# Index queries projected first, three tiles' selections beside later projections, and an attention of all C tiles and then all D tiles

## The chip, the cores and the metric

The kernel is one program on one core of a Trainium2 chip. The core has engines with a queue of their own each: TensorE (PE in the profile; PEld are its weight loads), VectorE (DVE), ScalarE (ACT), GpSimd (POOL), and SyncE (SP), which starts DMA transfers. They wait for one another by semaphores. The metric is the device time of one execution in microseconds (us); lower is better.

## The reference

One inference step of a hybrid encoder with two layers, for 1024 prompt tokens and 64 sample tokens that have a cache of 2048 past ones. The layer that matters here is the second ("odd") one. It projects the normalised input to nine groups of columns and runs two mixers: C, differential attention (4 heads of two score maps each), and D, attention of 8 heads in which an indexer selects, for each query, the 256 keys with the highest index score.

```python
def diff_attention(q, k, v, q_pos, lam, subln_g, lam_init):
    ...
        s = jnp.einsum('bqhmd,bshmd->bhmqs', qb, k).astype(jnp.float32) * HEAD_DIM ** -0.5
        ...
        s = s - slopes[None, :, None, None, None] * dist
        allowed = (k_pos[None, :] // CHUNK) <= (pb[:, None] // CHUNK)
        p = jax.nn.softmax(jnp.where(allowed, s, -jnp.inf), axis=-1)
        attn = p[:, :, 0] - lam * p[:, :, 1]
        return jnp.einsum('bhqs,bshe->bqhe', attn.astype(v.dtype), v)
...
def dsa_attention(q, k, v, q_idx, k_idx, w_idx, q_pos):
    ...
        score = jnp.einsum('bqhd,bsd->bqhs', qib, k_idx).astype(jnp.float32) * IDX_DIM ** -0.5
        index = jnp.einsum('bqhs,bqh->bqs', jax.nn.relu(score), wb.astype(jnp.float32)) * IDX_HEADS ** -0.5
        allowed = (k_pos[None, :] // CHUNK) <= (pb[:, None] // CHUNK)
        index = jnp.where(allowed[None], index, -jnp.inf)
        top_val, top_idx = lax.top_k(index, n_sel)
        ks = gather(k, top_idx)
        vs = gather(v, top_idx)
        ...
        s = s - slopes[None, None, :, :, None] * dist[:, :, None, None, :]
        s = jnp.where(jnp.isfinite(top_val)[:, :, None, None, :], s, -jnp.inf)
        p = jax.nn.softmax(s, axis=-1)
        o = jnp.einsum('bqkgs,bqskd->bqkgd', p.astype(v.dtype), vs)
```

Queries with at most 256 keys (the tiles 0 and 1 of 128 queries) need no selection. n_sel is 256; kernel and reference differ in form only: the kernel scores all keys and masks those that were not selected.

## The kernel before, in words

Activations lie transposed: 128 columns of a projection on the partitions, 1092 columns for the tokens (1024 prompt, 64 sample) along the row, in three blocks of 364.

**The projection** (`project_odd`) goes through 23 weight tiles, given by the list `ODD_TILES`: index keys `idx`, then `ck`, `dk`, `cv`, `dv` (keys and values of C and D), `cq`, `iq` (the index queries, four tiles), `dq`. For each tile SyncE loads the weights, VectorE splits them into two parts (L225, L227), TensorE multiplies them with the input (L241, "ring") and ScalarE copies the result from PSUM into the array `p` (L643). Keys and values are outputs too, as rows: two tiles later TensorE transposes them in three groups in the middle of its matmuls (L610), VectorE moves them from PSUM one iteration later (L657 to L669) and SyncE stores them (L565). Two buffers take these rows in turn.

**The attention** (`odd_attention`) works on query tiles of 128: C0 to C7, D0 to D7, and the sample's one of 64 for each mixer. A tile has four rounds, i = 0 to 3, and a round has two halves h, on TensorE: the scores of the next round's half (L2128 keys, L2132 distance bias, L2135 the penalty of D, L2137 corner of the mask), the transposes of the probabilities (L2154), the value product (L2170). VectorE takes the maximum of a half's scores (L2245) and normalises the outputs (L2257 to L2277), ScalarE takes the exponentials (L2228) and moves the transposes from PSUM (L2237). The last round of a tile issues the first scores of the next tile of the same *run*; at the end of a run and at the start of the next nothing overlaps.

**The selection** of query tile t (2 to 7, and the sample) has three parts. An *index stage*, `index_tensor` (L2340), `index_scalar` (L2365) and `index_vector` (L2374, L2378), makes the index scores in pieces of one head and one block of up to 512 keys; for this ScalarE first copies the index queries into a padded array (L2358, L2359). Then come 32 *steps* of a bitwise search for the 256th largest score, `select`: each counts over all keys how many are above a bound (`count_above`, L2402) and adjusts the bound in two operations on one column (L2418, L2419), each waiting for the one before. Last, `make_penalty` (L2425 to L2436) writes a mask that the scores of D add. All steps and penalties are VectorE's.

The order is the list `runs`: first C0, D0, C1 without selection; then, for each t from 2 to 7, the penalty of tile t-1, the index stage of tile t, and a run of D(t-1) and C(t), with four steps of tile t in each of its eight rounds; then the sample's index stage and a run of D7 with four steps of the sample's 2112 keys a round, the sample's C with the other sixteen, its penalty and its D. In a round the steps stand on VectorE as follows (`body`, `first = EACH * ...`, EACH being 4): the maximum of this round's second half, all steps but the last ("early"), the maximum of the next round's first half, the normalisation, the last step ("late"), and then the maximum of the next round's second half.

Of the kernel before, what the change touches and what calls it, by code (L numbers as in the profile page):

```python
# [10 lines left out]
I32 = mybir.dt.int32  # L11
# [475 lines left out]
def tile_of(p, tile):  # L487
    if isinstance(tile, int):
# [10 lines left out]
ODD_TURNED = [u for u, (name, _, _) in enumerate(ODD_TILES) if name in ("idx", "ck", "dk", "cv", "dv")]  # L499


def project_odd(m, norm):
# [21 lines left out]
    staged = [p[:, 14 + i, 0:512].rearrange("p (t c) -> p t c", t=4) for i in range(2)]  # L524
# [23 lines left out]
    with nc.Block() as block:  # L548

        @block.sync  # L550
        def _(sp):
# [24 lines left out]
            for u in range(tiles):  # L576
                ring.load(sp, 0, u, True, lambda slot: loads(u, slot))
# [19 lines left out]
        def _(pe):  # L597
            norm.tensor(pe)

            def turn(u, g):  # L600
                name, _, tile = ODD_TILES[u]
                n = group_at(u, g)
                if n >= 2:
                    pe.wait_ge(rows, n - 1)
                pe.wait_ge(ring.freed, ring.tiles + u + 1)
# [9 lines left out]
            for u in range(tiles):  # L615
# [14 lines left out]
        def _(act):  # L630
# [3 lines left out]
            for u in range(tiles):  # L634
                name, _, tile = ODD_TILES[u]
                if name == "cv" and tile == 8:
                    act.wait_ge(kept, 16)
                if name == "iq":
                    act.wait_ge(turned, group_at(ODD_TURNED[-1], 2) + 1)
                    for i in range(2):  # L640
                        act.wait_ge(stored[i], 16 * len(keys) * len(groups) // 2)
                act.wait_ge(ring.used, ring.pieces + u + 1)
                nc.scalar.activation(blocks(p[:, tile, :]), linear_out(m, u % 2), ACT.Copy).then_inc(ring.freed, 1)  # L643

        @block.vector
        def _(dve):
# [29 lines left out]
            for u in range(1, tiles):  # L676
                ring.split(dve, 0, 0, u, True)
                if u == 2:
# [5 lines left out]
                    dve.wait_ge(kept, 16)  # L684
                if u - 3 in ODD_TURNED:
                    for g in range(len(groups)):
                        move(u - 3, g)

# [1238 lines left out]
def odd_attention(m):  # L1927
# [9 lines left out]
    def narrow(n, dt):  # L1937
        return room(n // 2).bitcast(dt)

    q = room(256).rearrange("p (h q) -> p h q", h=2)  # L1940
    q_s = room(128)
    queries_room = room(1536)
# [859 lines left out]
```

## Time and profile before

| | |
|---|---|
| time, median of three runs | 3979.64 us (3976.7 to 3984.44) |
| profiled execution | 3979.64 us, its span 3977.9 us |
| TensorE busy, of the span | 3470.6 us, 87% |
| VectorE busy | 1891.7 us, 48% |
| ScalarE busy | 890.2 us, 22% |
| attention of the prompt tiles, 2106.1 to 2804.3 | 698.2 us |

Busy times are sums of what ran on an engine; matmuls are pipelined, so a busy TensorE is not one at its peak. An idle time counts only where the idle engine is the one that the end of the work waits for. The *granted clock* is the share of TensorE's full clock of 2.4 GHz that the chip allowed in a stretch: 1.00 is that level, 0.50 the lower one of 1.2 GHz, and values between them are a stretch with both.

### The profile page before, as it was taken

The page shows a single profiled execution, that of the slowest core. Times are in us where ns is not written, and L with a number is a line of the kernel's source. Part 1 is how long each engine was busy: PE and PEld are TensorE (multiplying, and loading weights), DVE is VectorE, ACT ScalarE, POOL GpSimd, SP SyncE. Part 2 cuts the span into 40 slices and gives each one's busy share as a digit, 9 for nine tenths or more (in the row PEclk, how much of TensorE's full clock was granted, in tenths as well). Part 3 has the DMA queues.
Part 4 walks back from the last instruction along what each step waited for, and adds up shares of the span by engine and source line. Part 5 has one row for each costly group of instructions (what it writes and reads, how often), then busy time and mean ns, then how long its engine had stood idle before and what let it go on. Part 6 is the DMA issues. An engine that isn't in the chain of part 4 may idle for free. (4 is left out here: it accounts for less than half of the span.)

```text
span 3977.9 us, 61276 instructions
## 1 busy us (share of the span) xinstructions
PE 3470.6 (87%) x26603; PEld 3170.4 (80%) x26603; DVE 1891.7 (48%) x3150; ACT 890.2 (22%) x1666; POOL 110.1 (3%) x52
## 2 busy tenths in 40 slices
PE   8978589878999999989996777787767899999996
PEld 8977279868999999988994445555546799999996
DVE  3415866545423232344213788888746522322245
ACT  1016311121201010102004444554331210101011
POOL 0020000002000000020000000000001100000001
PEclk9989589979999999999996788998878899999998
DMA  3110000021111111113210000002301111111111
GB/s 108 48 49 12 6 4 4 6 73 38 38 43 48 43 43 43 48 38 100 82 27 18 1 1 1 1 1 53 97 13 43 32 43 45 46 43 43 44 48 45
DMA packets 245986, 151.04 MB, mean 38 GB/s; under 512 B 33830, under 2 KB 240187, under 8 KB 244955
## 3 DMA queue, kind: packets, MB, share of 16 engines
q1 hardware_dynamic: 244760, 146.92, 12.5%
q8 instruction: 216, 3.54, 0.4%
q14 instruction: 48, 0.39, 0.0%
q10 hardware_dynamic: 962, 0.20, 0.0%
HBM read 127.08 MB, written 19.79 MB: 37 GB/s over the span
## 5 line engine op out<-in xcount | busy, mean ns | idle before, releaser
L241 PE MATMUL psum<-rounded,rounded 128*128 128x364 f32 x13464 | 2273.4, 331 | 62.4 <-DVE rounded L322 31.4
L241 PEld LDWEIGHTS psum<-rounded,rounded 128*128 128x128 f32 x13464 | 2257.4, 189 | 72.3 <-issue 56.2
L785 ACT ACTIVATE arena<-psum 128x1092 f32<-128x1092 f32 x64 | 69.4, 1084 | 1194.4 <-PE psum L241 1194.4
L799 DVE CAST rounded<-arena 128x1092 fp32r<-128x1092 f32 x64 | 46.7, 729 | 529.5 <-ACT arena L788 529.5
L1586 PE MATMUL psum<-arena 64*64 64x64 f32 x8160 | 256.8, 220 | 23.9 <-POOL arena L1770 12.5
L227 DVE TENSOR_TENSOR rounded<-arena,rounded 128x1024 fp32r<-128x1024 f32 x187 | 274.4, 1467 | 6.5
L1586 PEld LDWEIGHTS psum<-arena 64*64 64x64 f32 x8160 | 246.2, 136 | 35.4 <-DVE arena L1723 18.4
L2402 DVE TENSOR_SCALAR_CACHE_REDUCE arena<-arena 128x384 f16<-128x384 f32 (+6 forms) x231 | 265.5, 1149 | 4.3
L2170 PE MATMUL psum<-arena 128*128 128x128 f32 (+2 forms) x1424 | 217.9, 302 | 51.6 <-ACT arena L2237 49.0
L2170 PEld LDWEIGHTS psum<-arena 128*128 128x128 f32 (+1 forms) x1424 | 194.4, 211 | 76.1 <-issue 42.8
L225 DVE CAST rounded<-arena 128x1024 fp32r<-128x1024 f32 x187 | 131.0, 701 | 248.8 <-PE psum L241 238.4
L812 DVE TENSOR_TENSOR arena<-arena,psum 128x1092 f32<-128x1092 f32 x48 | 62.0, 1293 | 369.2 <-PE psum L241 369.2
L2154 PE MATMUL psum<-arena 128*128 128x128 f32 (+1 forms) x712 | 127.0, 309 | 66.3 <-ACT arena L2228 65.1
L2128 PE MATMUL psum<-arena 64*128 64x512 f32 (+5 forms) x464 | 135.0, 622 | 53.2 <-ACT arena L2214 20.5
L2245 DVE TENSOR_REDUCE arena<-psum 128x1 f32<-128x128 f32 (+8 forms) x136 | 115.2, 851 | 138.0 <-PE psum L2137 83.5
L2228 ACT ACTIVATE arena<-psum,arena 128x128 f32<-128x128 f32 (+8 forms) x136 | 110.9, 815 | 253.0 <-DVE arena L2245 252.8
L2154 PEld LDWEIGHTS psum<-arena 128*128 128x128 f32 (+1 forms) x712 | 89.7, 157 | 84.5 <-ACT arena L2228 82.3
L2128 PEld LDWEIGHTS psum<-arena 64*128 64x128 f32 (+1 forms) x464 | 57.8, 229 | 109.4 <-issue 92.0
L2237 ACT ACTIVATE arena<-psum 128x512 f32<-128x512 f32 (+3 forms) x240 | 107.9, 480 | 89.5 <-PE psum L2154 87.7
L352 ACT ACTIVATE arena<-arena 128x1092 f32<-128x1092 f32 x32 | 35.8, 1120 | 358.7 <-DVE arena L693 184.1
L1417 PE MATMUL psum<-arena 64*128 64x364 f32 (+1 forms) x96 | 53.6, 749 | 51.4 <-ACT arena L1446 18.7
L2340 PE MATMUL psum<-arena 128*128 128x512 f32 (+2 forms) x200 | 86.5, 597 | 12.7 <-ACT arena L2359 11.0
(246 smaller groups left out, 2586.0 us busy)
## 6 DMA issues: line engine op xcount, KB each, us to landing
arena<-in_w_ff_up SPq DMA_DIRECT2D x128, 256.0 KB, 3.1
arena<-in_w_ff_down SPq DMA_DIRECT2D x128, 256.0 KB, 3.0
arena<-in_w_in_odd SPq DMA_DIRECT2D x44, 256.0 KB, 3.2
arena<-in_w_in_even SPq DMA_DIRECT2D x40, 256.0 KB, 3.4
arena<-x_kept SPq DMA_DIRECT2D x2, 4368.0 KB, 13.4
x_kept<-x_joined SPq DMA_DIRECT2D x1, 4368.0 KB, 12.4
x_kept<-arena SPq DMA_DIRECT2D x1, 4368.0 KB, 12.5
arena<-in_x_prompt SPq DMA_DIRECT2D x8, 512.0 KB, 7.0
```

The lines of the kernel that those rows point to most:

```text
L225: nc.vector.tensor_copy(rounded(m, high), low).then_inc(self.weights_high, 1)
L227: nc.vector.tensor_tensor(rounded(m, low), low, rounded(m, high), ALU.subtract).then_inc(self.weights_split, 1)
L241: last = nc.tensor.matmul(m.ps[:, out:out + TB], rounded(m, w)[:, k, :], rounded(m, x(k))[:, b * TB:(b + 1) * TB], start=(k == 0 and n == ...
L1586: last = nc.tensor.matmul(out[o:o + 64, h, :], tile(lhsT, t)[o:o + 64, h, :], tile(rhs, t)[o:o + 64, h, :], start=(i == 0), stop=(i == len ...
L2128: nc.tensor.matmul(out(h, b, n), lhsT, keys[rows, b:b + n], start=True, stop=False)
L2154: last = nc.tensor.transpose(bank(m, bank_of(t, local, i))[0:k, (kt - a) * 128:(kt - a) * 128 + 128], probs_of(t, i)[:, h * TP + kt * 128: ...
L2170: last = nc.tensor.matmul(bank(m, OUT_BANK)[:, at:at + width], pt[0:k, h * 8 + kt, :], v, start=(kt == 0), stop=(kt == t.groups[-1][1] - 1))
L2228: nc.scalar.activation(probs_of(t, i)[:, h * TP:h * TP + t.nk], m.ps[:, h * 1024:h * 1024 + t.nk], ACT.Exp, bias=low[:, h:h + 1], accum_ou ...
L2237: last = nc.scalar.activation(pt[:, h * 8 + a:h * 8 + full, :], src[:, 0:full - a, :], ACT.Copy)
L2245: nc.vector.tensor_reduce(low[:, h:h + 1], m.ps[:, h * 1024:h * 1024 + t.nk], AX.X, ALU.max, negate=True)\
L2340: nc.tensor.matmul(bank(m, c % 4)[:, 0:n], queries_i[:, s, :], keys[:, b:b + n], start=True, stop=True).then_inc(index_made, 1)
L2402: tested_by(dve, nc.vector.tensor_scalar(ranks_of(t), index[:, 0:t.nk], than, 0.0, op, ALU.add, accum_out=counted))
```

## The change

The index queries `iq` are projected right after the index keys, followed by `cq` 1 to 3, the keys, the values, `cq` 0 and `dq`. With that the projection has what the index scores of tiles 2, 3 and 4 need by its tile 6. A new class `Selection` holds the index scores, steps and penalty, and is called from both functions:

- In the projection, TensorE makes the index pieces of tiles 2 and 3 (16) between the matmuls of weight tile 6, and those of tile 4 (16) in tile 7, two ahead of each of the eight blocks of the contraction, straight from `p` (the padded copy and ScalarE's copies are gone, but for the sample). ScalarE applies relu, VectorE adds the heads one iteration later.
- VectorE does the 32 steps of tile 2 in its iterations for the weight tiles 8 to 12, those of tile 3 in 13 to 17 and those of tile 4 in 18 to 22, six or seven an iteration, a third of them ahead of each of the three moves, and the penalty at the end of iterations 12, 17 and 22.
- The attention has runs of C tiles alone and one of all D tiles: the index stage of tile 5 with C0, C1, C2; that of tile 6 with C3, C4; that of tile 7 with C5, C6, C7; the sample's with D0 to D7. Each run spreads the 32 steps of its tile evenly over its rounds: two or three of tile 5 or 7, four of tile 6, one of the sample's. The sample's C has none.
- Penalties have rooms of their own; the search keeps its bound as two 16-bit halves to which it adds, where it was an xor on 32 bits; buffers are elsewhere.

```diff
-ODD_TILES = ([("idx", 2816, 17)] + [("ck", 512 + 128 * a, 4 + a) for a in range(4)] + [("dk", 2048, 16)]
-             + [("cv", 1024 + 128 * a, 8 + a) for a in range(4)] + [("dv", 2176, 12)]
-             + [("cq", 128 * a, a) for a in range(4)] + [("iq", 2304 + 128 * a, 12 + a) for a in range(4)]
-             + [("dq", 64 * a, 8 + a) for a in range(4)])
+ODD_TILES = ([("idx", 2816, 17)] + [("iq", 2304 + 128 * a, 12 + a) for a in range(4)]
+             + [("cq", 128 * a, a) for a in (1, 2, 3)] + [("ck", 512 + 128 * a, 4 + a) for a in range(4)]
+             + [("dk", 2048, 16), ("dv", 2176, 0)] + [("cv", 1024 + 128 * a, 8 + a) for a in range(4)]
+             + [("cq", 0, 0)] + [("dq", 64 * a, 8 + a) for a in range(4)])
...
+EARLY = (2, 3, 4)
+STEPS = 32
...
+    def score(self, pe, t, c, out):
+        s, b, n = t.pieces[c]
+        rows = slice(64 * (s // 4), 64 * (s // 4) + 64)
+        return self.nc.tensor.matmul(out[:, 0:n], self.m.p[rows, 12 + s % 4, t.cols], self.m.p[rows, 17, b:b + n],
+                                     start=True, stop=True)
...
+    def step(self, dve, t, n):
+        nc, sign = self.nc, self.sign
+        if n == 0:
+            self.count(dve, t, 0.0, ALU.is_ge)
+            self.after(dve, nc.vector.tensor_scalar(sign, self.counted, TOPK - 0.5, None, ALU.is_ge))
+            nc.vector.tensor_scalar(self.wanted, sign, 2.0 * TOPK - 1 - t.nk, t.nk - TOPK + 1.0, ALU.mult, ALU.add)
+            nc.vector.memset(self.bound, 2.0)
+            self.after(dve, nc.vector.tensor_scalar(sign, sign, 2.0, -1.0, ALU.mult, ALU.add))
+            self.after(dve, nc.vector.tensor_scalar(t.index, t.index, sign, None, ALU.mult))
+            return
+        bit = 1 << (31 - n)
+        unit, half, part = ((float(bit), float(bit >> 1), self.bound_low) if n > 15 else
+                            (float(bit >> 16), float(bit >> 17), self.bound_high))
+        self.count(dve, t, self.bound, ALU.is_ge)
+        if n == 15:
+            nc.vector.memset(self.bound_low, 1 << 15)
+        self.after(dve, nc.vector.tensor_scalar(self.too_high, self.counted, self.wanted, -unit, ALU.is_lt, ALU.mult))
+        self.after(dve, nc.vector.scalar_tensor_tensor(out=part, in0=self.too_high, scalar=half, in1=part,
+                                                       op0=ALU.add, op1=ALU.add))
...
+    scored = {6: early[0:2], 7: early[2:3]}
+    def pieces_in(u):
+        return [(t, c) for t in scored.get(u, ()) for c in range(len(t.pieces))]
+    def steps_in(u):
+        if not 8 <= u < 23:
+            return None, (), False
+        t, r = early[(u - 8) // 5], (u - 8) % 5
+        return t, range(STEPS * r // 5, STEPS * (r + 1) // 5), r == 4
...
+                pieces = pieces_in(u)
+                if u == min(scored):
+                    pe.wait_ge(doubled, 16)
+                    pe.wait_ge(rows, group_at(0, 2) + 1)
...
+                    for t, c in pieces[2 * k:2 * k + 2]:
+                        if t.base + c >= 2:
+                            pe.wait_ge(sel.relu, t.base + c - 1)
+                        sel.score(pe, t, c, bank(m, 3 + 4 * (c % 2))).then_inc(sel.made, 1)
...
+                for t, c in pieces_in(u + 1):
+                    _, _, n = t.pieces[c]
+                    act.wait_ge(sel.made, t.base + c + 1)
+                    if t.base + c >= 4:
+                        act.wait_ge(sel.read, t.base + c - 3)
+                    nc.scalar.activation(relu[:, (t.base + c) % 4, 0:n], bank(m, 3 + 4 * (c % 2))[:, 0:n], ACT.Relu)\
+                        .then_inc(sel.relu, 1)
...
+                for t, c in pieces_in(u - 1):
+                    s, _, _ = t.pieces[c]
+                    head = 2 * (s % 4) + s // 4
+                    sel.add_piece(dve, t, c, relu[:, (t.base + c) % 4], m.wn[:, t.qt, head:head + 1])
+                    if c + 1 == len(t.pieces):
+                        sel.close_corner(dve, t)
+                t, steps, last = steps_in(u)
+                for g in range(len(groups)):
+                    for n in steps[len(steps) * g // 3:len(steps) * (g + 1) // 3]:
+                        sel.step(dve, t, n)
+                    if u - 3 in ODD_TURNED:
                         move(u - 3, g)
+                if last:
+                    sel.make_penalty(dve, t)
...
-    runs = [(None, [queries(0, "C"), queries(0, "D"), queries(1, "C")])]
-    for qt in range(2, NQ + 1):
+        for c, (b, n) in enumerate(t.blocks):
+            dve.wait_ge(summed, c + 1)
+            nc.vector.tensor_copy(index[:, b:b + n], m.ps[:, b:b + n]).then_inc(joined, 1)
+        dve.wait_ge(joined, len(t.blocks))
+    runs, made = [], None
+    for qt, run in ((5, "C0 C1 C2"), (6, "C3 C4"), (7, "C5 C6 C7"), (NQ, "D0 D1 D2 D3 D4 D5 D6 D7")):
         if qt == NQ:
             cache_index = ("I", 0, count_on("turned", 4))
         t = index_tile(qt)
-        run = [queries(qt - 1, "D")]
-        if qt < NQ:
-            run.append(queries(qt, "C"))
-            run[1].topk = t
-        run[0].topk = t
+        t.previous, made = made, t
+        run = [queries(int(name[1]), name[0]) for name in run.split()]
+        for n, x in enumerate(run):
+            x.topk, x.turn, x.turns = t, 4 * n, 4 * len(run)
         runs.append((t, run))
...
-                    first = EACH * (i + (4 if t.kind == "C" else 0))
-                    steps = range(first, first + (EACH if t.topk else 0))
+                    steps = range(STEPS * (t.turn + i) // t.turns, STEPS * (t.turn + i + 1) // t.turns) if t.topk else ()
                     early = steps[:-1] if len(t.f.units) > 1 else steps[:2]
                     for h in t.f.units[1:]:
                         maximum(dve, t, i, h)
                     if t.sample and after:
                         maximum(dve, *after, 0)
-                    select(dve, t.topk, early)
+                    for n in early:
+                        sel.step(dve, t.topk, n)
                     if after and not t.sample:
                         maximum(dve, *after, 0)
                     normalise(dve, t, i)
-                    select(dve, t.topk, steps[len(early):])
+                    for n in steps[len(early):]:
+                        sel.step(dve, t.topk, n)
                 for t in each_round(dve, run, body):
...
```

In the attention, VectorE's queue shows what stands in a round. The next rows are a round of D6 before, from the maximum of a next first half (L2245) over the normalisation (L2257 to L2269) and one step of tile 7 (L2402, L2418, L2419; 1024 keys) to the maximum of the second half, and then the first early steps of the round behind it.

```order
L2245 TENSOR_REDUCE arena<-psum 128x1
L2257 RECIPROCAL arena<-arena 128x2
L2261 MEMSET arena 128x1
L2269 TENSOR_SCALAR arena<-psum,arena 128x64 x2
L2402 TENSOR_SCALAR arena<-arena 128x1024
L2418 TENSOR_SCALAR arena<-arena 128x1
L2419 SCALAR_TENSOR_TENSOR arena<-arena 128x1
L2245 TENSOR_REDUCE arena<-psum 128x1
L2402 TENSOR_SCALAR arena<-arena 128x1024
L2418 TENSOR_SCALAR arena<-arena 128x1
L2419 SCALAR_TENSOR_TENSOR arena<-arena 128x1
```

After, a round of the D run has two maxima in a row (L2392), the normalisation (L2404 to L2416) and one step of the sample's tile (L562, L581, L582; 2112 keys).

```order
L2392 TENSOR_REDUCE arena<-psum 128x1 x2
L2404 RECIPROCAL arena<-arena 128x2
L2408 MEMSET arena 128x1
L2416 TENSOR_SCALAR arena<-psum,arena 128x64 x2
L562 TENSOR_SCALAR arena<-arena 128x2112
L581 TENSOR_SCALAR arena<-arena 128x1
L582 SCALAR_TENSOR_TENSOR arena<-arena 128x1
L2392 TENSOR_REDUCE arena<-psum 128x1 x2
```

The early steps between two maxima are gone, and the one step stands in the place of the late step, with 2112 keys where it had 1024.

In the projection, an iteration of VectorE before consists of the split of the next weights (L225, L227) and the moves of transposed rows (L669).

```order
L225 CAST rounded_1024_13773<-arena 128x1024
L227 TENSOR_TENSOR rounded_1024_13769<-arena,rounded_1024_13773 128x1024
L669 COPY arena<-psum 128x512 x2
L669 COPY arena<-psum 64x128
```

After, steps of tile 2 (L562, L581, L582; 384 keys) stand ahead of each of its moves (L827); these are the rows of iteration 12 up to its first move, and its last step and move with the start of the penalty behind them.

```order
L225 CAST rounded_1024_13773<-arena 128x1024
L227 TENSOR_TENSOR rounded_1024_13769<-arena,rounded_1024_13773 128x1024
L562 TENSOR_SCALAR arena<-arena 128x384
L581 TENSOR_SCALAR arena<-arena 128x1
L582 SCALAR_TENSOR_TENSOR arena<-arena 128x1
L562 TENSOR_SCALAR arena<-arena 128x384
L581 TENSOR_SCALAR arena<-arena 128x1
L582 SCALAR_TENSOR_TENSOR arena<-arena 128x1
L827 COPY arena<-psum 128x512
...
L582 SCALAR_TENSOR_TENSOR arena<-arena 128x1
L827 COPY arena<-psum 64x128
L588 TENSOR_SCALAR arena<-arena 128x384
```

On TensorE two index pieces (L533) now stand ahead of the matmuls (L241) of each block of the contraction in weight tile 6.

```order
L533 MATMUL psum<-arena 128x384 x2
L241 MATMUL psum<-rounded_1092_9279,rounded_1024_13928 128x364 x3
L241 MATMUL psum<-rounded_1092_10372,rounded_1024_13773 128x364 x3
L241 MATMUL psum<-rounded_1092_9279,rounded_1024_13773 128x364 x3
L533 MATMUL psum<-arena 128x384 x2
```

They were a stage of the attention, ahead of the runs of D1, D2 and D3.

## Rows read from the trace of the kernel before

**Rows 1.** Page, section 1: busy time of each engine.

```profile
PE 3470.6 (87%) x26603; PEld 3170.4 (80%) x26603; DVE 1891.7 (48%) x3150; ACT 890.2 (22%) x1666; POOL 110.1 (3%) x52
```

**Rows 2.** Windows, the attention: from:to, us, busy by engine, granted clock, DMA share, GB/s.

```profile
2106.10:2804.30 698.20, 536.43 (x2798) 357.10 (x2798) 539.32 (x1411) 336.67 (x838) 0.00 (x0) 0.84 0.03 8
```

**Rows 3.** Timeline, a round of C7: start, duration, engine, line, tile.

```profile
2682.50 2.00 PE L2170 MATMUL psum<-arena 128*128 128x128 f32 x16
...
2685.27 1.27 DVE L2402 TENSOR_SCALAR_CACHE_REDUCE arena<-arena 128x1024 f16<-128x1024 f32 x1
...
2687.03 1.23 DVE L2245 TENSOR_REDUCE arena<-psum 128x1 f32<-128x1024 f32 x1
...
2689.55 1.09 PE L2154 MATMUL psum<-arena 128*128 128x128 f32 x8 [1.09 <-ACT arena L2228]
...
2690.57 1.99 PE L2128 MATMUL psum<-arena 64*128 64x512 f32 x8
...
2693.48 2.00 PE L2170 MATMUL psum<-arena 128*128 128x128 f32 x16
```

**Rows 4.** Windows, the rounds of C3.

```profile
2365.50:2399.00 33.50, 24.58 (x167) 19.09 (x167) 29.35 (x88) 16.27 (x43) 0.00 (x0) 0.94 0.00 1
```

**Rows 5.** Timeline, two steps over the sample's 2112 keys in succession.

```profile
2783.12 2.41 DVE L2402 TENSOR_SCALAR_CACHE_REDUCE arena<-arena 128x2112 f16<-128x2112 f32 x1
...
2786.02 2.41 DVE L2402 TENSOR_SCALAR_CACHE_REDUCE arena<-arena 128x2112 f16<-128x2112 f32 x1
```

**Rows 6.** Windows, the index stages of tiles 2, 3 and 4.

```profile
2166.20:2178.60 12.40, 8.51 (x22) 4.59 (x22) 4.86 (x9) 6.97 (x15) 0.00 (x0) 0.72 0.00 0
2235.70:2249.40 13.70, 9.71 (x22) 4.33 (x22) 11.04 (x24) 7.82 (x15) 0.00 (x0) 0.78 0.00 1
2310.60:2326.50 15.90, 11.95 (x40) 6.36 (x40) 13.91 (x32) 9.17 (x23) 0.00 (x0) 0.89 0.00 1
```

**Rows 7.** Timeline: tile 2's penalty, first and last; projection, a move and a copy-out.

```profile
2236.61 0.42 DVE L2425 TENSOR_SCALAR arena<-arena 128x384 f32<-128x384 f32 x1
...
2240.96 0.26 DVE L2436 TENSOR_SCALAR arena<-arena 128x384 bf16<-128x384 f16 x1
...
1912.96 0.28 DVE L669 COPY arena<-psum 64x128 f32<-64x128 f32 x1 [9.59 <-DMA out_d_k_p<-arena]
...
1985.31 1.08 ACT L643 ACTIVATE arena<-psum 128x1092 f32<-128x1092 f32 x1 [10.91 <-PE psum L241]
```

**Rows 8.** Windows: the run of D5 and C6, two D5 rounds, two C6 rounds.

```profile
2512.80:2594.00 81.20, 64.59 (x444) 47.22 (x444) 69.42 (x176) 40.25 (x93) 0.00 (x0) 0.98 0.00 1
2527.28:2546.12 18.84, 14.89 (x107) 11.05 (x106) 16.90 (x44) 9.85 (x24) 0.00 (x0) 1.00 0.00 1
2566.99:2586.88 19.89, 15.90 (x113) 11.63 (x112) 18.19 (x45) 10.22 (x22) 0.00 (x0) 1.00 0.00 1
```

**Rows 9.** Windows, a round of C0.

```profile
2114.28:2118.58 4.30, 3.36 (x14) 2.25 (x14) 1.47 (x8) 2.55 (x11) 0.00 (x0) 0.50 0.02 4
```

**Rows 10.** Windows, the rounds of D7.

```profile
2743.80:2804.30 60.50, 49.91 (x264) 37.59 (x264) 55.31 (x90) 22.37 (x44) 0.00 (x0) 0.78 0.00 1
```

**Rows 11.** Windows, a round of D6.

```profile
2633.90:2644.42 10.52, 8.40 (x60) 6.01 (x59) 9.25 (x22) 5.35 (x12) 0.00 (x0) 1.00 0.01 2
```

**Rows 12.** Windows, two rounds of D2.

```profile
2258.90:2265.50 6.60, 4.27 (x28) 2.75 (x28) 6.07 (x23) 3.41 (x10) 0.00 (x0) 1.00 0.00 0
2265.50:2274.00 8.50, 7.72 (x34) 5.46 (x34) 6.06 (x23) 3.52 (x10) 0.00 (x0) 0.60 0.01 2
```

**Rows 13.** Timeline, the sample: last transposes of C, start of the penalty, first D scores.

```profile
2882.07 1.97 PE L2295 MATMUL psum<-arena 128*128 128x64 f32 x8 [6.72 <-DVE arena L2269]
...
2887.72 1.32 DVE L2425 TENSOR_SCALAR arena<-arena 128x2112 f32<-128x2112 f32 x1
...
2904.29 1.19 PE L2128 MATMUL psum<-arena 128*128 128x512 f32 x1 [17.07 <-DVE arena L2436]
```

More of the change, by code:

```diff
@@ L10 @@
 BF16 = mybir.dt.bfloat16
-I32 = mybir.dt.int32
+U16 = mybir.dt.uint16
 ALU = mybir.AluOpType
@@ L502, in project_odd, with extent @@
+class Queries:
+    pass
+def extent(t, qt):
+    t.qt, t.sample = qt, qt == NQ
+    t.n = TS if t.sample else 128
+    t.cols = slice(qt * 128, qt * 128 + t.n)
+    t.nk = LS if t.sample else (qt + 1) * 128
+    t.blocks = [(b, min(512, t.nk - b)) for b in range(0, t.nk, 512)]
+    return t
 def project_odd(m, norm):
@@ L574, in store_values @@
                         .then_inc(values_stored, 16)
-            for u in range(tiles):
-                ring.load(sp, 0, u, True, lambda slot: loads(u, slot))
+            for u in range(tiles + 1):
+                if u < tiles:
+                    ring.load(sp, 0, u, True, lambda slot: loads(u, slot))
                 if u == 3:
@@ L604, in turn @@
                     pe.wait_ge(rows, n - 1)
+                if u == ODD_TURNED[1]:
+                    pe.wait_ge(sel.relu, early[-1].base + len(early[-1].pieces))
                 pe.wait_ge(ring.freed, ring.tiles + u + 1)
@@ L635, in _ @@
                 name, _, tile = ODD_TILES[u]
-                if name == "cv" and tile == 8:
+                if name == "iq" and tile == 12:
                     act.wait_ge(kept, 16)
[L638 to L641, printed above, removed]
+                if name == "cq" and tile == 0:
+                    act.wait_ge(turned, group_at([n for n, _, _ in ODD_TILES].index("dv"), 2) + 1)
+                if name == "dq":
+                    act.wait_ge(turned, group_at(ODD_TURNED[tile - 12], 2) + 1)
                 act.wait_ge(ring.used, ring.pieces + u + 1)
                 nc.scalar.activation(blocks(p[:, tile, :]), linear_out(m, u % 2), ACT.Copy).then_inc(ring.freed, 1)
+                for t, c in pieces_in(u + 1):
[5 more added lines that the diff above has]
+                        .then_inc(sel.relu, 1)
         @block.vector
@@ L1949, in odd_attention @@
     both = room(128)
-    w_s = room(4)
-    distP, distS = narrow(TP, F16), narrow(LS, F16)
-    slopes = narrow(256, F16).rearrange("p (h c) -> p h c", h=2)
+    distS = narrow(LS, F16)
     ident16, corner16 = narrow(128, BF16), narrow(128, BF16)
-    penalty = narrow(LS, BF16)
+    late = narrow(768 + 896 + 1024, BF16)
+    penalties = {**m.penalties, 5: late[:, 0:768], 6: late[:, 768:1664], 7: late[:, 1664:2688], NQ: late[:, 0:LS]}
     masks = CONST["strict"][0]
@@ L1957, in odd_attention @@
     p = m.p
-    spare = room(4 * T)
-    index = room(2 * T)
+    index = room(LS)
     second = m.arena[:, m.x_at:m.x_at + 8 * T]
@@ L1970, in odd_attention @@
     total = small[:, 32:48].rearrange("p (s c) -> p s c", s=2)
-    counted, sign, wanted, bound = (small[:, n:n + 1] for n in range(52, 56))
-    bound_bits, too_high = bound.bitcast(I32), small[:, 56:57].bitcast(I32)
+    sel = m.selection
+    sel.columns(small[:, 52:57])
+    selected, index_relu, index_made, index_read = sel.selected, sel.relu, sel.made, sel.read
     PT_BANK, TURN_BANK, OUT_BANK = 5, 4, 7
@@ L2035, in _ @@
             nc.vector.tensor_copy(distS, probs).then_inc(free, 1)
-    class Queries:
-        pass
-    counts = {"turned": 0, "index": 0, "out": 0, "tested": 0}
+    counts = {"turned": 0, "out": 0}
     def count_on(name, n):
@@ L2077, in index_tile @@
     def index_tile(qt):
-        t = extent(Queries(), qt)
-        heads = 4 if t.sample else 8
-        t.pieces = [(s, b, n) for s in range(heads) for b, n in t.blocks]
-        t.base = count_on("index", len(t.pieces))
-        t.number = qt - 2
-        return t
-    def ranks_of(t):
-        return (queries_room if t.sample else spare)[:, 0:LS // 2].bitcast(F16)[:, 0:t.nk]
+        return sel.tile(extent(Queries(), qt), index, ranks_s if qt == NQ else spare[:, 0:512], penalties[qt])
     def flat(ap):
@@ L2134, in scores @@
                 if t.penal:
-                    last = nc.tensor.matmul(out(h, b, n), ident16, penalty[:, b:b + n], start=False, stop=not edge)
+                    last = nc.tensor.matmul(out(h, b, n), ident16, penalties[t.qt][:, b:b + n], start=False, stop=not edge)
                 if edge:
```

188 lines of the change are left out of this document (94 added, 94 removed).

## The prediction

> **What bounds the kernel now.** I read the page first, then windows of the stretch that the change touches, then single rounds of it on the timeline. The page [rows 1] gives TensorE 87% of the span, VectorE 48%, ScalarE 22%: a mean over stages that differ. The odd layer's attention is the stretch from 2106.1 to 2804.3, 698.2 us [rows 2]; there VectorE is busy 539.3 (77%) and TensorE 536.4 at a mean granted clock of 0.84. Neither is full, so the bound has to be read from a round.
>
> [Rows 3] are one round of tile C7, from the start of one value product (L2170) at 2682.50 to the start of the same product a round later at 2693.48: 10.98. In order: value product 2.00, normalise to 2685.27 (0.77), one selection step to 2687.03 (1.76), the maximum of the second half and its exponential, whose transposes start at 2689.55 (2.52 after the step's end), the next scores at 2690.57 (1.02 later), the next value product 2.91 after that. The parts add up to 10.98, so this is a closed chain, and of the four selection steps of the round only the last, "late" one is a link of it. The other three stand between two maxima, while TensorE and ScalarE work. A round's period is therefore a base, plus its late step. Where it is short and the four steps big, VectorE is full instead: the stage of C3 has VectorE busy 29.35 of 33.50 [rows 4].
>
> The price of a step: over 1024 keys 1.76 [rows 3], over 2112 keys 2.90 from one start to the next [rows 5]. That is 0.00105 us a key: 384 keys 1.10, 512 1.23, 640 1.36, 768 1.49, 896 1.63.
>
> **The change, term by term.** Before, the run of D(t-1) and C(t) carries four steps of tile t in each round, and an index stage precedes it. After, tiles 2 to 4 are selected in the projection, the C tiles run beside the steps of tiles 5 to 7, and each of the 32 D rounds carries one step of the sample's 2112 keys. That one step is the last of its round, hence the late one.
>
> (a) Index stages removed: tiles 2, 3 and 4 took 12.40, 13.70 and 15.90 [rows 6], and tile 4's penalty, which stood in tile 5's stage, goes as well. Tile 2's ran from 2236.61 to 2241.22, 4.6 [rows 7]; tile 4's, with two thirds more keys, I put at 6. Together **-48**. The setup before them, the stages of tiles 5 to 7 and the sample's stay.
>
> (b) Fewer runs. Each run has a start and an end in which nothing overlaps. That of D5 and C6 is 81.20; two D5 rounds are 18.84 and two C6 rounds 19.89, so eight rounds make 77.5 and the rest is 3.7 [rows 8]. Four runs fewer: **-16** (bounds -12 and -20).
>
> (c) The C tiles, four rounds each. C0 had no step (period 4.30, [rows 9]) and gets late ones of 768 keys: +6. C1 likewise; with three steps in some rounds VectorE is nearly full: +7. C2's late step goes from 384 to 768 keys, +1.6. C3 and C4 are or become full of steps, so all four count: from 512 to 896 keys 4 x 4 x 0.40 = +6.4; C4, from 640 keys and with some slack left, +4.3. C5 +1.1, C6 +0.5, C7 nothing. **+27**.
>
> (d) The D tiles: the late step becomes 2.90. D0 +2.90 a round, D1 +1.79, D2 +1.66, D3 +1.53, D4 +1.40, D5 +1.26, D6 +1.13: 46.6 over their 28 rounds. The early steps that go gain nothing, as they lay beside TensorE. D7 gains: it took 60.50 with four steps of 2112 keys in each round and VectorE busy 55.31 [rows 10]. Its base follows from D5 and D6: 9.42 - 1.63 = 7.79 [rows 8] and 10.52 - 1.76 = 8.76 [rows 11], so 9.73, and with one step 12.63; four rounds and 2.5 of ends make 53, -7.7. Together **+39**.
>
> (e) The clock. Two D2 rounds with the same work took 6.60 at a granted clock of 1.00 and 8.50 at 0.60 [rows 12], and the difference is TensorE's: 4.27 busy against 7.72. In the first, TensorE was busy 65%. Rounds that grow by 1.5 while TensorE's work stays have it idle for more: D2 would fall to 52%, and I take all its rounds as slow, two more than now (+4), D3 the same (+4), D4 to D6 one or two rounds between them (+4), C1, C3 and C4 +2: **+14**. This is my choice. The bounds: no lower clock anywhere in the attention would give back about 1.9 for each of some 20 rounds and more, -30; the lower level all through the D tiles would be +35.
>
> A rule of the Trainium skill speaks for the same side: "TensorE: Matmul & The Clock Gate", section HAM oscillation, says that gaps of TensorE between bursts of matmuls let its clock be lowered again and again. By it the D tiles, with a longer gap in each round, would come near the upper bound of this term; the two D2 rounds agree in kind.
>
> (f) The projection. 16 pieces of tiles 2 and 3 go into weight tile 6 and 16 of tile 4 into tile 7. The eight passes of 512 columns that take 1.99 [rows 3] are four fp32 matmuls of two passes, 0.50 each; by columns the pieces come to 8 x (384 + 512 + 640) / 512 x 0.50 = 12. Pieces over rows 0 to 63 alternate with pieces over rows 64 to 127; if two such ran side by side it would be 6, which no row here shows, so I take 12. A projection tile is 11.99 (10.91 + 1.08, [rows 7]) and VectorE is mostly idle in it, so 6 or 7 steps of 384 to 640 keys fit. But the penalties of tiles 2 to 4 (4.6 to 6) stand at the end of an iteration, and the moves of turned rows to which TensorE's transposes are tied already wait 9.59 for a store [rows 7] and end well into the next tile; behind a penalty they come late twice, for some 3 each: +6. **+18**, bounds +6 (pieces at the lower price, no stall) and +35 (each of the 15 iterations late by one step more).
>
> (g) The end of the sample. Before, the last steps hold up the normalisation and the penalty until 2887.72, while the outputs' last transposes are at 2882.07; the sample's D scores begin at 2904.29 [rows 13]. After, sample C has no steps, so the penalty of the same length starts some 11.7 earlier (four steps): **-12** (bounds -6, -14).
>
> The sum is -48 - 16 + 27 + 39 + 14 + 18 - 12 = **+22**. The profiled execution took 3979.64, its span 3977.9 and 1.74 around it; it is the median itself. That gives **4002**. About 0.2%, 8 us, is what can be told from no change.
>
> **The rivals.** *VectorE is the bound, and all that it sheds comes off (faster).* Tiles 2 to 4 take 32 steps each and a penalty: 32 x (1.10 + 1.23 + 1.36) + 16 = 134 out of the attention, -100 net of (f) and some ends: 3880. For it: 77% busy over the stretch and 29.35 of 33.50 in C3. Against it: the closed chain of C7 at a full clock, and that the D rounds have room for early steps without growing. It decides if D4 to D6 rounds shorten although their late step grows. Chance 0.04. The Trainium skill, "Perfetto Trace Analysis", section Optimization Strategy, holds that interleaving stages with different limiting engines may bring time; putting selection beside the projection is that, and by it the result would lie here.
>
> *The clock holds (faster).* With fewer index stages, where the granted clock was 0.72 to 0.89 [rows 6], TensorE stays at the upper level in C0 to C4 and in D1 to D4, and (e) turns from +14 to -25: 4002 - 39 = 3963. For it: C stages stand together, and clock 1.00 shows where rounds follow one another. Against it: C0 shows 0.50 [rows 9] with 3.36 of 4.30 busy. It decides at a granted clock above 0.95 over the attention. Chance 0.15.
>
> *The parts cancel (same).* No clock loss beyond that of before and the pieces at the lower price: 4002 - 14 - 6 = 3982. Chance 0.22.
>
> *VectorE becomes the bound of the projection (slower).* If each of 15 iterations with 6.4 steps runs past its tile, (f) becomes +35 or more: 4019 to 4030. Against it: the idle times in [rows 7]. Chance 0.15.
>
> *The lower clock through all D tiles (slower).* (e) at +35: 4023. Chance 0.12.
>
> **How the numbers follow.** My forecast, 3990 to 4015, has 0.32; these six hold all. The likeliest gives 4002. Below 3966 lie the first rival and half of the second, about 0.11; above 4032 lie parts of the last two, about 0.08: the range is 3966 to 4032. Faster by over 8 us: 0.04 + 0.15 and a little of the cancelling case, 0.22; same 0.20; slower 0.58.
>
> **What would show it.** In the profile after: index pieces between the projection's matmuls in tiles 6 and 7, both tiles longer by 12 in sum, and TensorE's transposes waiting for VectorE's move behind a penalty; C7's period unchanged near 10.98; D6 at 11.65, D7 at 12.6, D0 near 6.9; C3 near 8.8; the granted clock of D1 to D3 below 0.8; and the sample's D scores about 12 earlier after the start of sample C. The prediction is wrong if D rounds don't grow with the late step (then something other than VectorE's order closes the chain), if the clock rises over the C tiles, or if the projection's iterations are held up throughout.

## The result and the profile after

The changed kernel takes 4029.12 us (median of four, 4027.3 to 4031.22), the kernel before 3978.17 beside it: ratio 1.0126, 95% interval 1.0114 to 1.0139. It is 51 slower; 22 slower was forecast. The profiled execution took 4028.93, its span is 4027.1, 49.2 above that of before.

The page after, busy time of the engines, answers to [rows 1]: nearly the same work, in more time.

```profile
PE 3488.8 (87%) x26583; PEld 3173.5 (79%) x26603; DVE 1892.3 (47%) x3157; ACT 880.2 (22%) x1654; POOL 109.8 (3%) x51
```

Four landmarks divide the span. The attention starts at 2134.4 where it started at 2106.1: **the projection costs 28.3**. The prompt's last outputs are transposed at 2865.0, so the attention lasts 730.6 where it lasted 698.2: **+32.4**. The sample's D scores start at 2953.13, 88.1 later, where it was 100.0: **-11.9**. What follows took 1073.6 and takes 1074.0. Windows of the profile after answer to [rows 2, 3, 8]: the attention, its D stage (here and below from D0's first maximum to the start of the prompt's last transposes), one round of D5, one of C7.

```profile
2134.40:2865.00 730.60, 530.99 (x2717) 351.13 (x2734) 442.70 (x1018) 313.17 (x794) 0.00 (x0) 0.78 0.03 8
2510.25:2865.01 354.76, 255.11 (x1300) 169.95 (x1316) 153.06 (x321) 137.08 (x355) 0.00 (x0) 0.74 0.00 1
2726.63:2740.30 13.67, 10.21 (x54) 6.91 (x54) 5.22 (x10) 4.92 (x12) 0.00 (x0) 0.75 0.00 1
2437.01:2447.99 10.98, 9.05 (x64) 6.59 (x63) 6.58 (x15) 5.78 (x12) 0.00 (x0) 1.00 0.01 1
```

In the attention VectorE's busy time fell from 539 to 443 and the stretch grew: that engine is not its bound. C7's round is 10.98, as before. The round of D5 went from 9.42 at a granted clock of 1.00 to 13.67 at 0.75. The timeline of that round shows why (start, duration, engine, line):

```profile
2729.04 0.47 DVE L2416 TENSOR_SCALAR arena<-psum,arena 128x64 f32<-128x64 f32 x2 [1.25 <-PE psum L2317]
2729.43 2.40 DVE L562 TENSOR_SCALAR_CACHE_REDUCE arena<-arena 128x2112 f16<-128x2112 f32 x1
...
2732.32 0.96 DVE L2392 TENSOR_REDUCE arena<-psum 128x1 f32<-128x768 f32 x1
2733.32 0.90 ACT L2375 ACTIVATE arena<-psum,arena 128x768 f32<-128x768 f32 x1 [3.04 <-DVE arena L2392]
...
2734.36 1.54 PE L2301 MATMUL psum<-arena 128*128 128x128 f32 x6 [2.69 <-ACT arena L2375]
...
2735.84 2.93 PE L2275 MATMUL psum<-arena 64*128 64x512 f32 x8
...
2740.30 0.96 DVE L2392 TENSOR_REDUCE arena<-psum 128x1 f32<-128x768 f32 x1 [7.02 <-PE psum L2284]
```

The maximum (2732.32) waits 2.89 for the step between it and the normalisation, the exponential waits for the maximum, and TensorE idles 2.69 ahead of the transposes. Its scores then take 2.93, four passes of 512 columns and four of 256 (the row names the first form alone), where eight of 512 took 1.99 in [rows 3], and VectorE in turn waits 7.02 for them.

### The profile page after: what moved, and what is told of

Read it like the earlier page. It is cut to its first block and busy times, and to the rows that moved or that the text cites. A ratio compares the mean times of both kernels' runs of the same rounds, so it can differ in the third digit from the quotient of the medians.

```text
span 4027.1 us, 61249 instructions
## 1 busy us (share of the span) xinstructions
PE 3488.8 (87%) x26583; PEld 3173.5 (79%) x26603; DVE 1892.3 (47%) x3157; ACT 880.2 (22%) x1654; POOL 109.8 (3%) x51
## 5 line engine op out<-in xcount | busy, mean ns | idle before, releaser
L241 PE MATMUL psum<-rounded,rounded 128*128 128x364 f32 x13464 | 2279.2, 331 | 61.4 <-DVE rounded L322 30.5
L241 PEld LDWEIGHTS psum<-rounded,rounded 128*128 128x128 f32 x13464 | 2258.5, 189 | 77.4 <-issue 60.9
L227 DVE TENSOR_TENSOR rounded<-arena,rounded 128x1024 fp32r<-128x1024 f32 x187 | 276.7, 1480 | 6.5
L562 DVE TENSOR_SCALAR_CACHE_REDUCE arena<-arena 128x384 f16<-128x384 f32 (+6 forms) x231 | 265.4, 1149 | 3.6
L2392 DVE TENSOR_REDUCE arena<-psum 128x1 f32<-128x256 f32 (+8 forms) x136 | 115.5, 852 | 277.9 <-PE psum L2284 206.4
L225 DVE CAST rounded<-arena 128x1024 fp32r<-128x1024 f32 x187 | 128.5, 687 | 187.4 <-PE psum L241 177.3
L2375 ACT ACTIVATE arena<-psum,arena 128x256 f32<-128x256 f32 (+8 forms) x136 | 110.8, 815 | 334.7 <-DVE arena L2392 334.4
L2275 PE MATMUL psum<-arena 64*128 64x512 f32 (+5 forms) x464 | 154.7, 709 | 28.3 <-DVE arena L599 13.0
L363 POOL TENSOR_TENSOR arena<-arena 128x1092 f32<-128x1092 f32 x28 | 82.0, 2929 | 259.4 <-ACT arena L352 259.4
```

The source lines that it names most:

```text
L225: nc.vector.tensor_copy(rounded(m, high), low).then_inc(self.weights_high, 1)
L227: nc.vector.tensor_tensor(rounded(m, low), low, rounded(m, high), ALU.subtract).then_inc(self.weights_split, 1)
L241: last = nc.tensor.matmul(m.ps[:, out:out + TB], rounded(m, w)[:, k, :], rounded(m, x(k))[:, b * TB:(b + 1) * TB], start=(k == 0 and n == ...
L363: nc.gpsimd.tensor_tensor(m.square_sum, m.square_sum, m.squares_of[:, u % 2, :], ALU.add)\
L562: self.after(dve, self.nc.vector.tensor_scalar(t.ranks, t.index, than, 0.0, op, ALU.add, accum_out=self.counted))
L2275: nc.tensor.matmul(out(h, b, n), lhsT, keys[rows, b:b + n], start=True, stop=False)
```

## The experiments

| kernel | median us | ratio to before, 95% interval |
|---|---|---|
| after | 4029.12 | 1.0126 (1.0114 to 1.0139) |
| d_step_early | 3911.88 | 0.9824 (0.9807 to 0.984) |
| all_early | 3888.96 | 0.977 (0.9754 to 0.9786) |
| half_late | 3987.62 | 1.0017 (1.0007 to 1.0026) |
| clock_filler | 3994.68 | 1.0029 (1.0017 to 1.0041) |
| alternating_runs | 3980.8 | 1.0007 (0.9997 to 1.0017) |
| before_all_early | 3982.14 | 1.0005 (0.9996 to 1.0015) |
| alternating_early | 3891.19 | 0.9785 (0.9769 to 0.9801) |
| pairs_two_halves | 4023.58 | 1.0107 (1.009 to 1.0124) |
| early_pairs_penalty | 3879.65 | 0.9744 (0.9727 to 0.976) |

**The place of the D rounds' step.** d_step_early:

```diff
-                    early = steps[:-1] if len(t.f.units) > 1 else steps[:2]
+                    early = steps[:2] if t.sample else steps if len(steps) == 1 else steps[:-1]
```

> The kernel after the change, with the one selection step of a D round put between the maximum of the second half and the maximum of the next round's first half instead of behind the normalisation. Theory A (a late step is a link of the round's chain, and the longer gap that it leaves on TensorE lowers TensorE's granted clock): a D round loses its 2.90, except where the shadow is too short (D0 to D2 keep one or two of it), and the rounds of D4 to D7 come back to a granted clock near 1.00, so that D5's period goes from 13.68 to about 8 and the D stage, 357 now, to about 255; the whole 3925, between 3905 and 3945. Theory B (the order of the step doesn't matter: the D rounds are long because TensorE and ScalarE have no C work beside them): periods stay, 4029. Theory C (the step is on the chain but the clock has another cause): 2.9 a round at most and D5 near 10.8, 3945 or more.

Measured: 3911.9, 117 less, inside theory A's range and outside those of B and C. Its windows of the D stage, a D5 round and a D6 round:

```profile
2511.77:2751.55 239.78, 205.70 (x1317) 146.61 (x1317) 152.82 (x324) 134.11 (x355) 0.00 (x0) 0.89 0.00 1
2649.30:2657.37 8.07, 7.41 (x56) 5.58 (x56) 5.13 (x11) 4.82 (x12) 0.00 (x0) 1.00 0.00 0
2684.55:2693.50 8.95, 8.49 (x62) 6.23 (x62) 5.39 (x12) 5.29 (x12) 0.00 (x0) 1.00 0.00 0
```

The same steps, ahead of one maximum and the normalisation, take the stage from 354.8 to 239.8. 32 steps of 2.9 are 93; the other 22 go with the clock's rise from 0.74 to 0.89. The D5 round of 8.07 is within 0.3 of the base of 7.79 that the prediction worked out. The timeline shows the step (2651.95) behind the maximum that it used to hold up (2651.09):

```profile
2651.09 0.95 DVE L2392 TENSOR_REDUCE arena<-psum 128x1 f32<-128x768 f32 x1
...
2651.95 2.40 DVE L562 TENSOR_SCALAR_CACHE_REDUCE arena<-arena 128x2112 f16<-128x2112 f32 x1
...
2652.13 0.91 ACT L2375 ACTIVATE arena<-psum,arena 128x768 f32<-128x768 f32 x1
```

all_early does the same to all runs:

```diff
-                    early = steps[:-1] if len(t.f.units) > 1 else steps[:2]
+                    early = steps
```

> The kernel after the change, with every selection step of a round, in C runs too, between the maximum of the second half and the maximum of the next round's first half. Theory A: beside what d_step_early gains, the late steps of C0 to C2 (1.49) and C5 to C7 (1.76) leave their chains, up to 18 and 21; C7's period from 10.98 to about 9.3; C3 and C4, where VectorE is full with four steps, unchanged. 3890, between 3870 and 3915. Theory B: 4029.

Measured 3889.0. The D stage is unchanged from d_step_early (240.1 for 239.8). A C7 round, with two or three steps, went from 10.98 to 9.5 at the same clock. A C4 round, with four, did not change: 9.08, and 9.10 in the kernel after (the row by itself), with VectorE busy for all but 0.5 of it in both.

```profile
2485.21:2725.33 240.12, 206.25 (x1317) 146.59 (x1316) 152.79 (x324) 133.89 (x355) 0.00 (x0) 0.89 0.00 1
2425.00:2434.50 9.50, 8.86 (x64) 6.60 (x66) 6.62 (x15) 5.75 (x14) 0.00 (x0) 1.00 0.00 0
2289.57:2298.65 9.08, 5.55 (x44) 4.15 (x42) 8.55 (x23) 4.05 (x12) 0.00 (x0) 1.00 0.00 1
```

```profile
2305.15:2314.25 9.10, 6.16 (x47) 4.60 (x45) 8.58 (x23) 4.50 (x12) 0.00 (x0) 1.00 0.01 2
```

**The clock: a step of half the length, and work added to TensorE.** half_late:

```diff
-        self.count(dve, t, self.bound, ALU.is_ge)
+        if t.sample:
+            k = t.nk // 2
+            self.after(dve, nc.vector.tensor_scalar(t.ranks[:, 0:k], t.index[:, 0:k], self.bound, 0.0, ALU.is_ge,
+                                                    ALU.add, accum_out=self.counted))
+        else:
+            self.count(dve, t, self.bound, ALU.is_ge)
```

> The kernel after the change, with each step of the sample's search counting over the first 1056 of the 2112 keys only (half of the search's reads are left out), at the same place: a late step of about 1.79 instead of 2.90. Theory A: 1.1 less in each of 32 D rounds, -35, and the rounds of D5 to D7, whose late step is then as long as D6's was before (1.76, period 10.52), are back at a granted clock of 1.00: D5 9.6, D6 10.55, D7 11.5; the whole 3970. Theory C (step on the chain, clock from another cause): -35 only, 3994. Theory B: 4029.

Measured 3987.6, 42 less than the kernel after: between the forecasts of A and C. A D5 round is back at 1.00 and takes the 9.59 that base plus 1.79 gives, as A has it; the stretches of D6 and D7 came back only in part (0.88), with rounds at either level.

```profile
2691.50:2701.09 9.59, 7.66 (x56) 5.74 (x55) 4.13 (x11) 4.92 (x12) 0.00 (x0) 1.00 0.00 0
2723.40:2768.00 44.60, 37.27 (x234) 26.88 (x233) 17.57 (x40) 22.09 (x49) 0.00 (x0) 0.88 0.00 1
2771.80:2825.00 53.20, 45.09 (x281) 33.33 (x279) 20.94 (x48) 23.64 (x47) 0.00 (x0) 0.88 0.00 1
```

clock_filler leaves the late step whole, and gives TensorE work that no one reads in its gap:

```diff
+        if t.kind == "D" and not t.sample and h == 1:
+            local = groups[0][0]
+            pe.wait_ge(moved, place(t, i, local) - 1)
+            for _ in range(3):
+                nc.tensor.matmul(bank(m, bank_of(t, local, i)), m.c("ident"), p[:, 16, 0:512], start=True, stop=True)
         pe.wait_ge(t.f.E[h].sem, t.f.E[h].done(r, "exp"))
```

> The kernel after the change (late step in its place), with three extra matmuls of fp32 over 512 columns, whose result is overwritten, on TensorE in each D round, just ahead of its wait for the exponential of the second half, where it idles. Theory A (the late step and, on top of it, a lower clock that TensorE's idle time brings): work is added and the time falls. The periods come down to base plus late step at the upper level: D2 8.2, D4 9.6, D5 10.7, D6 11.65, D7 12.6, granted clock over the D stage above 0.95 where it is 0.73 now; about 45 less in 32 rounds, 3985, between 3970 and 4005. Theory C (the clock is a bystander and what is idle costs nothing): the periods stay or grow by what the fillers delay, 4029 to 4050.

Measured 3994.7, 34 less with more work. Ten executions fall into two groups, 3979.6 to 3983.8 (four, the profiled one of 3982.53 among them) and 3994.5 to 3995.8 (six); what sets them apart is not seen from one profile, and the windows here are of the first group. The D stage, 38 shorter than in the kernel after, and a D5 round:

```profile
2506.31:2823.11 316.80, 278.46 (x1491) 174.26 (x1509) 153.01 (x321) 136.11 (x355) 0.00 (x0) 0.97 0.00 1
2684.14:2694.83 10.69, 10.05 (x62) 6.78 (x63) 3.82 (x7) 4.92 (x12) 0.00 (x0) 1.00 0.01 2
```

The round of 10.69 is base plus late step (7.79 + 2.90), where the kernel after takes 13.67. So of D5's growth by 4.25, 1.27 is the longer step on the chain, and 2.98 is TensorE's lower clock, which goes when TensorE's idle time is filled and nothing else is changed.

**The order of the runs.** alternating_runs keeps the projection of the kernel after and alternates C and D again:

```diff
-            pe.wait_ge(rows_turned, NQ)
+            pe.wait_ge(rows_turned, 2 * NQ - 1)
...
-    for qt, run in ((5, "C0 C1 C2"), (6, "C3 C4"), (7, "C5 C6 C7"), (NQ, "D0 D1 D2 D3 D4 D5 D6 D7")):
+    for qt, run in ((5, "C0 D0 C1 D1 C2 D2"), (6, "C3 D3 C4 D4"), (7, "C5 D5 C6 D6 C7"), (NQ, "D7")):
...
-            x.topk, x.turn, x.turns = t, 4 * n, 4 * len(run)
+            x.topk, x.turn, x.turns = t, 4 * n, 4 * len(run) if qt < NQ else 8
...
+    sample_c.topk, sample_c.turn, sample_c.turns = made, 4, 8
```

> The kernel after the change with the projection as it is there (queries first, tiles 2 to 4 selected in it), but runs in which C and D tiles alternate: tile 5's steps beside C0 D0 C1 D1 C2 D2, tile 6's beside C3 D3 C4 D4, tile 7's beside C5 D5 C6 D6 C7, the sample's beside D7 and the sample's C, four a round, as before the change. Theory A: D0 to D6 have late steps of 1.49 to 1.76 instead of 2.90, 28 rounds of some 1.3, -36, and less of the lower clock, -20; given back are the 12 of the sample's end and the four steps of 2112 keys in each D7 round, +8: 3993, between 3970 and 4010. Theory F (the loss is in the projection part and the order of the attention is worth little): 4020 or more.

Measured 3980.8: in theory A's range, and no different from the kernel before. The first maximum of the sample's C is at 2817.12 in this profile and at 2817.14 in that of before, so the attention gives back the 28 that the projection costs. The 48 between the kernel after and this one lie in the order of the runs, with the late step that it brings; the projection's 28 stay in both.

before_all_early makes the four steps of the kernel before early (the edit of all_early for the prompt's tiles).

> The kernel before the change with one edit: all four steps of a round of the prompt's tiles are early. Theory A: with four steps the shadow is too short for the fourth (C7: 5.2 between the two maxima, four steps 7.0), so in the rounds with big steps VectorE is full and little is gained: C7 from 10.98 to no less than 10.3, D5 from 9.42 to no less than 9.0; small steps (tiles 2 and 3) gain up to 1 a round. 3965, between 3945 and 3982. Theory G (the place of the step is all that matters, and the change has no share in what all_early gained): about 3890.

Measured 3982.1: no gain, at the upper end of A. Two D5 rounds, and two rows from the second:

```profile
2523.54:2535.70 12.16, 10.83 (x57) 7.86 (x59) 8.45 (x23) 5.66 (x16) 0.00 (x0) 0.72 0.01 1
2535.70:2544.67 8.97, 6.96 (x52) 5.18 (x51) 8.45 (x24) 3.96 (x10) 0.00 (x0) 1.00 0.00 0
```

```profile
2541.01 0.22 PE L2137 MATMUL psum<-arena 128*128 128x128 bf16 x1
...
2543.09 0.96 DVE L2245 TENSOR_REDUCE arena<-psum 128x1 f32<-128x768 f32 x1
```

One gained (9.42 to 8.97), one fell to the lower clock (12.16); over the attention the granted clock went from 0.84 to 0.82 and the time from 698.2 to 699.4. In the round at 1.00 the next first half's scores end at 2541.2, and their maximum starts behind the fourth step, at 2543.09: the wait has moved there, and little is gained. What is gained, rounds at the lower clock take back.

alternating_early joins both: the mixed runs with one or two steps a round, all early.

> The runs of alternating_runs, with all steps of the prompt's tiles early. Theory A (a late step is paid in full, and an early one is free as long as the steps of a round fit between the two maxima; here one or two of 768 to 1024 keys, where the kernel before had four): the 56 rounds of C0 to C7 and D0 to D6 that have a late step of 1.49 to 1.76 lose most of it, while D7, with four steps of 2112 keys, is full and stays: 56 x 1.2 = -67, 3914, between 3895 and 3940. Theory H (the mixed order has no room for them, as four early steps had none in before_all_early): 3970 to 3985.

Measured 3891.2, below A's range, and as fast as all_early (the intervals overlap). With the steps early, the order of C and D tiles makes no difference here.

**The projection's two costs.** pairs_two_halves:

```diff
+        if t.qt == 4:
+            t.pieces = [(s + 4 * j, b, n) for s in range(4) for b, n in t.blocks for j in range(2)]
...
-            dve.wait_ge(self.read, t.base + c + 1 - len(t.blocks))
+            dve.wait_ge(self.read, t.base + c + (0 if t.qt == 4 else 1 - len(t.blocks)))
```

> The kernel after the change, with the order of tile 4's index pieces in the projection such that two pieces that follow one another are of two heads on different halves of the rows (0 to 63 and 64 to 127), over the same keys. In the profile after, two pieces of tile 2 or 3, which are on different halves, take 0.85 (384 keys each) and 1.06 (512 each), while the two of tile 4, 512 and 128 keys of the same head, take 1.27. Theory D (matmuls over 64 rows run side by side when they are on different halves): 512 and 512 take 1.06, 128 and 128 about 0.3, so eight pairs fall from 10.2 to 5.4 and the time by 5, to 4024. Theory E (a short pass of 128 columns costs as much as a long one): nothing, 4029.

Measured 4023.6, 5.5 less, as theory D has it; in the profiles tile 7 takes 19.5 where it took 23.7. Pieces (L533) between blocks of the projection in the kernel after: of heads on two halves, 512 keys each, then of tile 4, one head, 512 and 128 keys; and then (L536) tile 4 in pairs, 512 and 512, 128 and 128 (the last row is cut by the end of its window).

```profile
1897.63 1.13 PE L533 MATMUL psum<-arena 64*128 64x512 f32 x4
1898.69 1.77 PE L241 MATMUL psum<-rounded,rounded 128*128 128x364 f32 x9
1900.39 1.34 PE L533 MATMUL psum<-arena 64*128 64x512 f32 x4
1901.66 1.77 PE L241 MATMUL psum<-rounded,rounded 128*128 128x364 f32 x9
```

```profile
1900.90 1.13 PE L536 MATMUL psum<-arena 64*128 64x512 f32 x4
1901.96 1.76 PE L241 MATMUL psum<-rounded,rounded 128*128 128x364 f32 x9
1903.65 0.49 PE L536 MATMUL psum<-arena 64*128 64x128 f32 x4
1904.07 0.95 PE L241 MATMUL psum<-rounded,rounded 128*128 128x364 f32 x4
```

early_pairs_penalty adds both edits, moves a penalty behind the next iteration's first move, and has no step ahead of that move:

```diff
+                first = t is not None and t.number and (u - 8) % 5 == 0
...
-                    for n in steps[len(steps) * g // 3:len(steps) * (g + 1) // 3]:
+                    cut = [0, 0, len(steps) // 2, len(steps)] if first else [len(steps) * k // 3 for k in range(4)]
+                    for n in steps[cut[g]:cut[g + 1]]:
...
+                    if g == 0 and first:
+                        sel.make_penalty(dve, early[t.number - 1])
-                if last:
+                if last and u == tiles - 1:
                     sel.make_penalty(dve, t)
```

> The kernel after the change with all steps early, tile 4's pieces paired over the two halves of the rows, and the penalties of tiles 2 and 3 moved from the end of an iteration of the projection to the next one, behind its first move. Theory A: all_early (3889) less 5 for the pairs and about 6 for the two stalls of the transposes behind a penalty (4.7 and 1.8 in the profile after): 3878, between 3872 and 3885. If the stall only moves to the second group of transposes: 3884.

Measured 3879.7, the fastest, 9.3 below all_early and 2.6% below the kernel before. The projection ends 7.9 earlier than in the kernel after (last copy to `p` at 2113.65 against 2121.57): 4.3 from the pairs; of the 7.5 of stalls 3.7 went, and the rest moved to the tile after (15.42 where the tile with the penalty had taken 17.74).

## Why the prediction was wrong

Its direction and its chain held, and the time lies inside its range. Two terms of its sum were too small: the attention came out 16 above the terms for it, the projection 10 above (f). Rivals had each of them large alone (for (f) by iterations of VectorE that run past their tiles, which did not happen); no case had both.

**What held.** Late step and base: D0's round 6.84 (6.9 forecast), C7's 10.98 (10.98), C3's 8.8 (8.8), and, with the clock held by the filler, D5's 10.69 (10.68). The sample's end: -11.9 (-12). VectorE as the bound fell: it shed 97 of its busy time in the attention, which grew.

**Term (e), the clock, was mis-sized.** I let two more rounds each of D2 and D3 fall to the lower clock, and one or two of D4 to D6. All of D5 and parts of D6 and D7 fell too: D5 at 13.67 for 10.68 makes 12 alone. From D5's first maximum to the last transposes the kernel after and clock_filler show

```profile
2699.66:2865.01 165.35, 127.95 (x718) 88.68 (x727) 66.68 (x125) 64.94 (x143) 0.00 (x0) 0.82 0.00 1
```

```profile
2678.72:2823.11 144.39, 133.83 (x790) 89.31 (x800) 66.66 (x125) 64.40 (x143) 0.00 (x0) 1.00 0.00 1
```

That is 21 for the clock of D5 to D7, for which (e) had at most 4; the 17 are about the attention's excess of 16. The step that failed is the choice of the rounds that fall. It was made from TensorE's busy share in a D2 round and took D5 and D6 as nearly safe, D7 as wholly so. The idle time that the late step makes stands in one piece, 2.69 on the timeline above; whether the length of that piece counts or the idle time of a round in sum, no run here separates, as the filler changes both. The D stage at 0.74 is close to the last rival, the lower clock through all D tiles, for which I wrote 4023 and a chance of 0.12. The rule of the Trainium skill that I had named spoke for it ("TensorE: Matmul & The Clock Gate", section HAM oscillation: waits between bursts of matmuls lower the clock again and again). Its example has longer waits than the 2.69 here, and the trace agrees in kind: the D stage takes 354.8 at 0.74, and 316.8 at 0.97 with the gap filled.

**Term (f), the projection, was mis-sized:** +28.3 for +18. Tiles 6 and 7 take 21.20 and 23.74 where a tile takes 12.0, so the pieces cost 20.9 and not 12; the transposes behind penalties cost 7.5 and not 6. The copies to `p` (L794) end one tile each; the transpose that waits for the move behind tile 2's penalty stands in the third row:

```profile
1900.50 1.08 ACT L794 ACTIVATE arena<-psum 128x1092 f32<-128x1092 f32 x1 [0.63 <-PE psum L241]
1924.24 1.08 ACT L794 ACTIVATE arena<-psum 128x1092 f32<-128x1092 f32 x1 [1.16 <-PE psum L241]
1989.19 0.30 PE L752 MATMUL psum<-arena 128*64 128x128 f32 x1 [3.66 <-DVE arena L827]
1991.93 1.08 ACT L794 ACTIVATE arena<-psum 128x1092 f32<-128x1092 f32 x1 [16.66 <-PE psum L241]
```

The price of 0.25 a pass from [rows 3] was that of passes that already ran side by side on two halves of the rows; I took that for the solo price and named running side by side as a discount. Tile 4's pair, on one half, took 1.27 for 512 and 128 columns in two passes each, where side by side 512 and 512 took 1.06. The Trainium skill has the rule ("TensorE: Matmul & The Clock Gate", section Part 3: Packing small matmuls: matmuls on different groups of rows run at the same time); the two pairs agree with it, and the prediction did not use it. On top, each of 16 blocks with pieces took 1.70 for its own nine passes where it took 1.50, 3.2 in all, for which I had no term.

**What stays open.** How much the lower clock already cost the kernel before in its D rounds, and so the size of (e) by itself, I did not take apart; nor did I the other terms of the attention, which are known only in sum. Why D6 and D7 came back only in part in half_late is open too.

## What to carry to other kernels

Ask of each piece of filler work not how long it is but where in the engine's queue it stands: the same 32 steps made the D stage 115 us longer behind the normalisation than ahead of it, where they lay in the shadow of other engines. Where a change lengthens the idle time of TensorE in a loop, price the round at the lower clock too, and fill the gap with work that no one reads to see what the clock is worth. The rearrangement itself was worth nothing until the steps could be early, and early steps were worth nothing in the kernel before, with four in a round; the gain, 2.1 to 2.6%, needed both. That fewer steps in a round is what the rearrangement gave is read from the rounds of C4 and C7 in all_early, not tested by itself.

## What the runs showed of the hardware

Extra matmuls shortened the program: three of fp32 over 512 columns in each D round raised the granted clock from 0.74 to 0.97 and cut the D stage from 354.8 to 316.8. Fp32 matmuls over 64 rows run side by side when their rows are on different halves: two of 512 columns, in two passes each, took 1.06; on one half two of 512 and 128 columns took 1.27. Blocks of nine of the projection's matmuls with such pieces ahead of them took 1.70, without 1.50.
